# Two layers' token mixers: projections from three products of upper and lower float32r parts

### What is the reference?

```python
def token_mixer_2(u, w_in, b_gate, attn_sink, pool_w, pool_scale, w_br_attn, w_br_pool, w_out, cos, sin):
    proj = u @ w_in                                   # 1024 -> 512 q, 128 k, 128 v, 512 p, 1024 ga, 1024 gb
    q, k, v, p, ga, gb = jnp.split(proj, splits, axis=-1)
    ...
    y_attn = windowed_gqa(q, k, v, attn_sink) @ w_br_attn      # 512 -> 1024
    y_pool = multiscale_pool(p, pool_w, pool_scale) @ w_br_pool
    gate_a = jax.nn.sigmoid(ga + b_gate[:D_MODEL])
    gate_b = jax.nn.sigmoid(gb + b_gate[D_MODEL:])
    return (gate_a * y_attn + gate_b * y_pool) @ w_out

# each layer, twice:
h = h + 0.5 * swiglu(rms_norm(h, ffn1_norm[l]), ffn1_w1[l], ffn1_w3[l], ffn1_w2[l])
h = h + token_mixer_2(rms_norm(h, mix_norm[l]), ...)
h = h + 0.5 * swiglu(rms_norm(h, ffn2_norm[l]), ffn2_w1[l], ffn2_w3[l], ffn2_w2[l])
```

### What does the change do?

In both layers' mixers the inputs, gates, branches and output use the three products. ScalarE casts and VectorE subtracts for the 21 slots of the mixer too; `w_lo` (three buffers) becomes `ring_lo`, which lies over the ring, so a lower part is written where its slot was. The mixer's activations get two parts as well: the turned input, the attention output `a2T`, the pooled `mixT` and the gated sum `mT` (for which VectorE now does four operations an output instead of two). The branches take the pool part before the attention part, and the inputs go slot by slot. The scores, the attention's products, the pooling and the transposes stay float32. The buffers of the mixer move to other places. The core of the diff:

```diff
+MIX_AT = 33
+SPLIT_SLOTS = 87
...
+        with nc.sbuf_tensor("ring_lo", [P, RING, SLOT], F32R) as ring_lo:
+            pass
...
-        w_lo = sb("w_lo", [P, SPLITS, SLOT], F32R)
...
+                def upper(n):
+
+                    turn = l * (LAYER_SLOTS // RING) + (first + n) // RING
+                    act.wait_ge(sig(f"slot_loaded{n % RING}"), turn * 16 + 16)
+                    if n >= SPLITS:
+
+                        act.wait_ge(sig("slot_used"), l * LAYER_SLOTS + first + n + 1 - SPLITS)
+                    A.copy(w_hi[:, n % SPLITS, :], ring[:, n % RING, :]).then_inc(sig("w_hi_ready"), 1)
...
                 norm(1)
-                norm_turned(1)
+                upper_turned(1)
+                for n in range(MIX_AT + 2, MIX_AT + 7):
+                    upper(n)
...
+                upper(MIX_AT + 7)
...
+                    upper(MIX_AT + 8 + k)
...
-                A.copy(a2T, ps[:, 0:2, :].rearrange("p b (j t) -> p (b j) t", j=2)).then_inc(sig("a2T_kept"), 1)
+                A.copy(a2T[:, 0], ps[:, 0:2, :].rearrange("p b (j t) -> p (b j) t", j=2)).then_inc(sig("a2T_hi"), 1)
+                for n in range(MIX_AT + 16, FFN_AT[1] + 2):
+                    upper(n)
...
+                def lower(n):
+
+                    dve.wait_ge(sig("w_hi_ready"), l * SPLIT_SLOTS + n + 1)
+                    V.tensor_tensor(ring_lo[:, n % RING, :], ring[:, n % RING, :], w_hi[:, n % SPLITS, :].bitcast(F32),
+                                    ALU.subtract).then_inc(sig("w_ready"), 1)
...
+                for n in range(MIX_AT + 7, MIX_AT + 10):
+                    lower(n)
                 scores(0)
+                lower(MIX_AT + 10)
                 probabilities(0)
+                lower(MIX_AT + 11)
                 scores(1)
+                lower(MIX_AT + 12)
                 keep_att(0)
                 keep_att(2)
+                lower(MIX_AT + 13)
                 probabilities(1)
+                lower(MIX_AT + 14)
+                for g in range(4):
+                    if g == 0:
+                        dve.wait_ge(sig("mixT_hi"), l + 1)
+                    last = V.scalar_tensor_tensor(mixT[:, 1, g, :], bank(2 + g // 2)[:, (g % 2) * T:(g % 2 + 1) * T],
+                                                  lcol("pool_scale", g), mixT[:, 0, g, :].bitcast(F32),
+                                                  ALU.mult, ALU.subtract)
+                last.then_inc(sig("mixT_ready"), 1)
                 keep_att(4)
                 keep_att(6)
+                lower(MIX_AT + 15)
+                dve.wait_ge(sig("a2T_hi"), l + 1)
+                V.tensor_tensor(a2T[:, 1], ps[:, 0:2, :].rearrange("p b (j t) -> p (b j) t", j=2),
+                                a2T[:, 0].bitcast(F32), ALU.subtract).then_inc(sig("a2T_ready"), 1)
                 for k in range(KD):
                     dve.wait_ge(sig("branch2_ps"), l * KD + k + 1)
                     g = sgate[:, k, :, :].rearrange("p g t -> p (g t)")
                     step(V.tensor_tensor(g, bank(6 + k % 2), g, ALU.mult))
-                    V.tensor_tensor(mT[:, k, :], sgate[:, k, 0, :], sgate[:, k, 1, :],
-                                    ALU.add).then_inc(sig("mT_ready"), 1)
-                    if k in (5, 7):
-
-                        lower(1, (k - 5) // 2)
+                    V.tensor_tensor(mT[0][:, k, :], sgate[:, k, 0, :], sgate[:, k, 1, :], ALU.add)
+                    step(V.tensor_tensor(sgate[:, k, 0, :], sgate[:, k, 0, :], sgate[:, k, 1, :], ALU.add))
+                    V.tensor_tensor(mT[1][:, k, :], sgate[:, k, 0, :], mT[0][:, k, :].bitcast(F32),
+                                    ALU.subtract).then_inc(sig("mT_ready"), 1)
+                    if k % 2 == 1:
+                        lower(MIX_AT + 16 + k // 2)
+                for n in range(MIX_AT + 20, FFN_AT[1] + 2):
+                    lower(n)
...
-                def pair(at, w, b, ready):
+
+                def split(n):
+
+                    pe.wait_ge(sig("w_ready"), l * SPLIT_SLOTS + n + 1)
+                    return w_hi[:, n % SPLITS, :], ring_lo[:, n % RING, :]
+
+                def pair(w, b, ready):
 
                     for g in range(2):
                         for k in range(KD):
                             a = g * 1024 + k * P
                             last = g == 1 and k == KD - 1
-                            mm(b[:, g * T:(g + 1) * T], w[:, a:a + P], uT[:, k, :], start=k == 0, stop=k == KD - 1,
-                               free=int(last), ready=ready if last else None)
+                            product3(b[:, g * T:(g + 1) * T], [v[:, a:a + P] for v in w],
+                                     (u_hi[:, k, :], u_lo[:, k, :]), k == 0, k == KD - 1,
+                                     free=int(last), ready=ready if last else None)
...
+                def token_in(n, ks, out, ready=None):
+                    w = split(MIX_AT + n)
+                    for i, k in enumerate(ks):
+                        if n < 2 and k % 2 == 0:
+                            pe.wait_ge(sig("u_ready"), l * 12 + 4 + k // 2 + 1)
+                        for t in range(TT):
+                            last = t == 1 and k == ks[-1]
+                            product3(out(t), [v[:, k, t * P:(t + 1) * P] for v in (u_hi, u_lo)],
+                                     [v[:, i * 512:(i + 1) * 512] for v in w], k == 0, k == KD - 1,
+                                     free=int(last), ready=ready if last else None)
+
+                token_in(0, range(0, 4), lambda t: bank(4 + t))
+                token_in(1, range(4, 8), lambda t: bank(4 + t))
+                w = split(MIX_AT + 2)
                 for t in range(TT):
                     for k in range(KD):
-                        w = slot(at + k // 4, turns)
-                        a = (k % 4) * 512
-                        mm(bank(t), uT[:, k, t * P:(t + 1) * P], w[:, a:a + 512], start=k == 0, stop=k == KD - 1,
-                           free=int(t == 1 and k % 4 == 3))
-                w = slot(at + 2, turns)
-                for t in range(TT):
-                    for k in range(KD):
-                        mm(bank(2)[:, t * T:(t + 1) * T], uT[:, k, t * P:(t + 1) * P], w[:, k * T:(k + 1) * T],
-                           start=k == 0, stop=k == KD - 1, free=int(t == 1 and k == KD - 1))
-                for t in range(TT):
-                    for k in range(KD):
-                        w = slot(at + 3 + k // 4, turns)
-                        a = (k % 4) * 512
-                        mm(bank(3 + t), uT[:, k, t * P:(t + 1) * P], w[:, a:a + 512], start=k == 0, stop=k == KD - 1,
-                           free=int(t == 1 and k % 4 == 3), ready=sig("qkvp_ps") if t == 1 and k == KD - 1 else None)
+                        product3(bank(2)[:, t * T:(t + 1) * T], [v[:, k, t * P:(t + 1) * P] for v in (u_hi, u_lo)],
+                                 [v[:, k * T:(k + 1) * T] for v in w], k == 0, k == KD - 1,
+                                 free=int(t == 1 and k == KD - 1))
+                token_in(3, range(0, 4), lambda t: bank(3 * (1 - t)))
+                token_in(4, range(4, 8), lambda t: bank(3 * (1 - t)), sig("qkvp_ps"))
...
+                    pair(split(MIX_AT + 5 + k), bank(6 + k % 2), sig("gate_ps"))
...
+                for k in range(KD):
+                    w = split(MIX_AT + 13 + k // 2)
                     if k >= 2:
                         pe.wait_ge(sig("mT_ready"), l * KD + k - 1)
-
-                branches(at + 13, turns, lambda k: bank(6 + k % 2), kept2, lambda i: a2T[:, i, :],
-                         lambda i: mixT[:, i, :], sig("branch2_ps"))
-                pe.wait_ge(sig("mT_ready"), l * KD + KD)
-                token_out(at + 17, turns, 0, lambda k: mT[:, k, :], KD, sig("mixer_ps"))
+                    for g, y in ((1, mixT), (0, a2T)):
+                        if k == g == 0:
+                            pe.wait_ge(sig("a2T_ready"), l + 1)
+                        for i in range(4):
+                            a = (k % 2) * 1024 + g * 512 + i * P
+                            last = g == 0 and i == 3
+                            product3(bank(6 + k % 2)[:, g * T:(g + 1) * T], [v[:, a:a + P] for v in w],
+                                     (y[:, 0, i, :], y[:, 1, i, :]), i == 0, i == 3,
+                                     free=int(last and k % 2 == 1), ready=sig("branch2_ps") if last else None)
+                for i in range(KD // 2):
+                    w = split(MIX_AT + 17 + i)
+                    pe.wait_ge(sig("mT_ready"), l * KD + 2 * i + 2)
+                    for t in range(TT):
+                        for j in range(2):
+                            k = 2 * i + j
+                            for c in range(2):
+                                a = j * 1024 + c * 512
+                                last = j == c == 1
+                                product3(bank(2 * t + c), [v[:, k, t * P:(t + 1) * P] for v in mT],
```

(99 more changed lines are left out.)

5 lines of the change are left out of this document (removed).

### Where does the old version spend its time?

The page is one execution under the profiler, slowest core; times in us unless marked ns, Lnnn a source line. Parts: engine busy times, 40 slices in busy tenths (PEclk is TensorE's granted clock), DMA queues, the critical chain, the costliest instruction groups (busy, mean ns, idle before and its releaser), DMA issues.

```text
span 2533.0 us, 29925 instructions
## 1 busy us (share of the span) xinstructions
PE 2200.5 (87%) x12098; PEld 1418.9 (56%) x12098; DVE 707.2 (28%) x987; ACT 518.3 (20%) x665; POOL 0.2 (0%) x4
## 2 busy tenths in 40 slices
PE   6999898777777777777776999999999999999998
PEld 2477674222122222222221999686998999686998
DVE  3422533000000000000001655123554655123554
ACT  2301101000000000000001433141333433132333
POOL 0000000000000000000000000000000000000000
PEclk9999997888887888888878999999999999999999
DMA  8236334999999999999999455333455455323552
GB/s 350 99 133 247 152 116 156 422 422 422 421 422 422 422 422 422 422 422 422 422 422 408 150 183 183 133 117 133 167 185 197 173 183 186 138 109 133 183 183 92
DMA packets 91389, 658.39 MB, mean 260 GB/s; under 512 B 10144, under 2 KB 10528, under 8 KB 11808
## 3 DMA queue, kind: packets, MB, share of 16 engines
q1 hardware_dynamic: 88992, 647.01, 64.5%
q10 hardware_dynamic: 2304, 10.05, 1.1%
HBM read 655.97 MB, written 1.05 MB: 259 GB/s over the span
## 4 chain that ended last, share of the span: by engine, by line
PE 66%; DMA 26%; DVE 4%; ACT 2%; issue 1%; SPq 0%; ACTq 0%; DVEq 0%
PE ps L1082 65%; DMA ring<-stream_dram 26%; PE ps L1091 2%; ACT later L470 1%; DVE later L921 0%; DMA wide<-filt_dram 0%; DVE later L915 0%; DVE later L911 0%; DVE wide L785 0%; DVE wide L792 0%; DVE area_n L619 0%; ACT wide L426 0%; ACT area_n L326 0%; DVE x_tok L995 0%; DVE area_h L687 0%
## 5 line engine op out<-in xcount | busy, mean ns | idle before, releaser
L1082 PE MATMUL ps<-ring,later 128*32 128x512 f32 x3072 | 580.6, 753 | 209.8 <-DMA ring<-stream_dram 178.5
L1082 PEld LDWEIGHTS ps<-ring,later 128*32 128x32 f32 x3072 | 112.1, 124 | 647.2 <-DMA ring<-stream_dram 449.5
L1082 PE MATMUL ps<-u_hi,w_hi 128*128 128x256 f32 x1408 | 400.5, 284 | 2.9 <-DVE u_lo L973 2.9
L1082 PE MATMUL ps<-u_lo,w_hi 128*128 128x256 f32 x1408 | 399.9, 284 | 0.0
L1082 PE MATMUL ps<-u_hi,w_lo 128*128 128x256 f32 x1408 | 399.8, 284 | 0.0
L961 DVE TENSOR_TENSOR w_lo<-ring,w_hi 128x2048 fp32r<-128x2048 f32 x132 | 302.4, 2292 | 156.1 <-ACT w_hi L503 156.1
L503 ACT CAST w_hi<-ring 128x2048 fp32r<-128x2048 f32 x132 | 250.5, 1900 | 158.7 <-PE ps L1082 122.1
L1082 PEld LDWEIGHTS ps<-u_hi,w_hi 128*128 128x128 f32 x1408 | 271.7, 193 | 6.6 <-DVE u_lo L973 3.1
L1082 PEld LDWEIGHTS ps<-u_lo,w_hi 128*128 128x128 f32 x1408 | 271.8, 193 | 1.4
L1082 PEld LDWEIGHTS ps<-u_hi,w_lo 128*128 128x128 f32 x1408 | 271.7, 193 | 0.0
L1082 PE MATMUL ps<-area_h,ring 128*128 128x256 f32 (+1 forms) x1152 | 266.1, 391 | 1.8 <-DVE wide L825 1.8
(11 more groups left out here) (229 smaller groups left out, 1534.2 us busy)
## 6 DMA issues: line engine op xcount, KB each, us to landing
ring<-stream_dram SPq DMA_DIRECT2D x616, 1024.0 KB, 14.6
wide<-filt_dram ACTq DMA_DIRECT2D x1, 1728.0 KB, 7.2
wide<-tabs_dram ACTq DMA_DIRECT2D x1, 1408.0 KB, 10.2
tabs<-tabs_dram ACTq DMA_DIRECT2D x1, 1296.0 KB, 5.6
x_tok<-x_dram ACTq DMA_DIRECT2D x1, 1024.0 KB, 14.3
area_n<-ctx_dram ACTq DMA_DIRECT2D x1, 1024.0 KB, 18.8
fin_rows<-fin_rows_dram ACTq DMA_DIRECT2D x2, 512.0 KB, 3.9
out_dram<-x_tok SPq DMA_DIRECT2D x2, 512.0 KB, 2.6
```

The source lines that it names most:

```text
L1082: ins = M.matmul(out, lhsT, rhs, start=start, stop=stop, **more)
```

### How fast was the old version?

| what | us |
|---|---|
| median of 3 runs | 2532.51 (2531.64 to 2533.93) |
| span of the profiled execution | 2533.0 |
| TensorE matmul busy | 2200.5 (87%) |
| VectorE busy | 707.2 (28%) |
| ScalarE busy | 518.3 (20%) |
| mixer of the first layer, from its first projection to its last sum | 1594.3 to 1765.8 |

### Faster or slower?

Faster: a run takes 1.4% less time than it did.

The kernel after takes 2498.07 us (median of 4 runs, 2495.09 to 2499.19) against 2532.22 us before (4 runs, 2531.64 to 2533.93). The ratio is 0.9857 with a 95% interval of 0.9845 to 0.9869: 34 us faster.

A forecast was written before the change was run, and what follows sets the result against it. TensorE was taken to bound the mixers; cheaper matmuls give about 27 us a layer, less about 9 us not arriving leaves some 18, or 36 us in two layers: 2497 us, range 2482 to 2515 us.

The forecast's parts named there:

- 18 of the 27 us a layer: Each layer's mixer: cheaper matmuls save TensorE about 27 us, of which some 18 us remain.
- Inputs: Mixer's qkv and pool inputs: the saving of about 7 us should pay fully.
- Gates and attention: Mixer's attention stretch: gates save 9.5 us, less a transpose wait of 3 to 4 us and another 1 us.
- a pause of the transposes: Attention stretch: VectorE reaches the second scores late, behind two subtractions, and keeps the next transposes waiting 3 to 4 us.
- the second part of the attention output: Attention stretch: making this part costs another 1 us.
- a few us at the lower clock: Mixers: each new pause can also bring a few us at TensorE's lower clock.
- the sum of 9 us lost: Each layer's mixer: about 9 us of the 27 us saving does not arrive.
- Branches: Mixer's branches: two outputs cost TensorE 5.8 us but VectorE 6.5 us, so most of the 4.8 us saved goes.
- Output: Mixer's output product: the saving of about 6 us should pay fully.
- The strongest rival: Mixers: split work chains, clock halves for 40% of starts, 42 us lost against 27 a layer, about 2563 us; slower 0.03.

### Why was the prediction right?

**The main cause.** The kernel became 34 us faster because three float32r matmuls take TensorE less time than the one float32 matmul that they replace, in a part of the program where TensorE sets the pace. With the three matmuls turned back into one float32 matmul, and all casts, subtractions, buffers and the new order kept, the kernel took 2533.7 us, 1.0001 times the time before (0.9991 to 1.001); without the new matmuls the rest of the change brings nothing. The traces have the prices: 0.36 against 0.435 us for 256 columns, 0.69 against 0.87 us for 512. Over 208 and 64 products in each mixer that is 27 us, 54 us in two layers. With the casts and subtractions cut to 16 columns the kernel took 2473.8 us, 59 us less than before, so nothing but this split work stands in the way of the 54.

The page "FP8 and Floating Point Precision" of the Trainium skill, in its section "TensorE Precision Notes", says that true FP32 takes four passes through the array, one for each pair of high and low halves. The times agree with four: 256 more columns cost a float32 product 0.43 us (0.87 less 0.435) and a float32r matmul 0.11 us (0.23 less 0.12). Three float32r matmuls leave the low times low product out. They cost 83% of the float32 product at 256 columns and 79% at 512, not 75%: by the same two differences each float32r matmul has about 0.01 us that does not grow with its columns, and the float32 product next to none.

**The loss.** The prediction kept 18 of the 27 us a layer, as casts and subtractions would make TensorE wait. The two mixers gained 21.5 and 20.3 us by the trace, and 34 us was measured for the whole where 36 was forecast. The loss is the split work: with VectorE's subtractions cut to 16 columns the kernel took 2480.7 us, 17 us less than after the change, and with the casts cut as well 6.9 us less again.

**Point by point, in the first layer's mixer.**

- Inputs, forecast 7 us, measured 9.8. The matmuls give 6.8: with the single float32 matmul, at full clock, the stage took 34.7 us, and 27.9 with three (32 products of 512 columns and 16 of 256). The other 3 us are the clock: the kernel before had a granted clock of 0.50 (the 1.2 GHz level) from 1594 to 1600 us, at the start of this stage, and the kernel after 1.00 from 1597 on. In the second layer it was 0.52 from 2160 to 2166 us before, and 0.96 from 2145 to 2150 after. This term wasn't forecast, and no run shows that the change is its cause: the low stretch at the border ahead of a mixer lasted between 3 and 10 us in the traces of the six kernels (before, after and the four others).
- Gates and attention, forecast a 9.5 us gain on the gates, 3 to 4 us lost to a pause of the transposes, 1 us for the second part of the attention output, and a few us at the lower clock, for which the sum of 9 us lost has no room. Measured: a net gain of 1.6 us, so 8 us lost; a pause of 3.2 us and the clock at 0.66 of full over the 10 us with the pause, which is 7 us at half clock and costs about 3 us. With two subtractions moved behind the second scores and the first copy, the pause was 0.3 us, this stage took 68.0 us instead of 72.6, and the kernel 2484.2 us instead of 2498.1. So the pause and its cause were as forecast. A wait of 1.4 us for ScalarE's copy of a transposed block came on top; it went when the casts were cut to 16 columns. The attention output's second part cost 0.7 us.
- Branches: forecast was that most of the 4.8 us would go, as VectorE needs 6.5 us for what costs TensorE 5.8. **This step failed**: the stage gained the 4.8 us. (The terms given for the 6.5 us, two products of 0.69 us, six operations of 0.42 us and a subtraction of 2.3 us, add to 6.2; the trace has 6.6, with a wait of 0.5 us for a cast in it.) Two middle outputs did take 6.6 us, but against 6.9 before, and this cost TensorE only two waits of 0.7 us. The last two outputs took TensorE 5.7 us (1717.30 to 1723.04), since the output product behind them starts with the first gated sums and no longer waits for the last. That wait had been 1.2 us. Another, 1.4 us for the attention output, became 0.7 us, as the pool part of the first output now goes first. The step priced the middle of the stage and took it for the whole, and it left out what the new order gives.
- Output, forecast 6 us, measured 5.2.
- Outside the mixers 6 us were lost in the profiled execution, which the forecast didn't hold. 2.6 us lie before the first mixer, where the same mark stood between 1587 and 1590 us in the six traces. 3.4 us lie in the feed-forward blocks, at whose starts the kernel after has some 7 us more at half clock: 10 against 7 us behind the border near 1950 us, 7 against 3 behind the one near 2300. The length of this low stretch differs from one kernel to the next. Behind the first mixer it is 7 us both before and after the change, and there is none in the kernel with the moved subtractions. Why is open.

So the mechanism and the side held: cheaper matmuls, part of the gain lost to waits for the split. That 2498 us came so near the 2497 us forecast is partly luck. The gains at the inputs and in the branches were forecast 3 and some 4 us a layer too small; the loss in the gates was forecast 3 us too small, and the 6 us outside the mixers not at all. These errors made up for one another.

The strongest rival, in which the split work chains up and the clock falls for 40% of the starts, had some of the right waits but not their extent: in the attention part of the first layer the clock was low in one stretch of 7 us, in that of the second in two of 3 us each.

### What carries over to other kernels?

Price a change of matmul form by the starts of two matmuls one after the other in the trace, per product and not per record, since a float32 product shows as two records. Where TensorE sets the pace and weights come early, three matmuls of float32r parts took 17 to 21% less time here than one float32 matmul (0.36 against 0.435 us, 0.69 against 0.87), and the kernel keeps that if the engines that make the parts have time in the same stretch. These engines follow one fixed order: put a split that is needed two gates from now behind the operation for which TensorE waits next. Here two subtractions moved behind the scores gave 14 us, two fifths of what the whole change had brought.

### What did the hardware show that was not expected?

At a border between blocks TensorE's last matmul and the next block's first start 7.3 us apart in both kernels (1587.01 to 1594.32, 1589.59 to 1596.85), with the transposes between them. In both the clock fell to half some 3 us after that last matmul. In the kernel before it stayed there for 10 us, through the first 6 us of the mixer; in the kernel after it was back at full after 3 us, before the mixer's first matmul. First the kernel before:

```profile
1590.00:1594.00 4.00, 2.93 (x15) 2.13 (x12) 2.65 (x6) 1.79 (x5) 0.00 (x0) 0.53 0.66 231
1594.00:1600.00 6.00, 5.68 (x7) 2.52 (x8) 0.00 (x0) 0.06 (x1) 0.00 (x0) 0.50 0.05 20
```

Then the kernel after:

```profile
1592.00:1597.00 5.00, 3.65 (x17) 3.41 (x18) 2.56 (x6) 2.86 (x9) 0.00 (x0) 0.66 0.57 185
1597.00:1625.00 28.00, 28.00 (x148) 24.02 (x149) 13.61 (x11) 10.71 (x9) 0.00 (x0) 1.00 0.44 155
```

The pauses are equally long but not alike inside: the kernel before makes the 16 transposes in two groups of 8 (from 1589.57 and 1591.21 us), the kernel after in one run (from 1592.62). Whether that decides it, no run shows: with the subtractions cut to 16 columns there are two groups of 8 in both layers, and the stretch at the lower level lasted 7 us in the first and 3 us in the second. So a pause of the same length can cost 3 us more or not, and a forecast that crosses such borders can't be better than that.
